# RWKV loop of a two-block kernel: products that need no state issued earlier, wider streams, and another buffer for one gate sum

### What does this kernel compute?

```python
def step(state, inp):
    r_t, w_t, k_t, v_t, kk_t, a_t = inp
    sa = jnp.einsum('bhvk,bhk->bhv', state, -kk_t)
    state = (state * w_t[:, :, None, :] + sa[..., None] * (kk_t * a_t)[:, :, None, :]
             + v_t[..., None] * k_t[:, :, None, :])
    return state, jnp.einsum('bhvk,bhk->bhv', state, r_t)
...
_, out = lax.scan(step, state0, (tm(r), tm(decay), tm(k), tm(v), tm(kk), tm(a)))
```

### Which lines change?

- z is now two runs of eight matmuls into a PSUM bank of the other kind (`tp`): `G` times `v` (`z_begin`), which needs no state, is issued at the end of the round before; `w_a2` times the state follows when the state is there. The accumulation is opened by the first matmul of a bank and not by each pair.
- The output is cut in the same way: `w_r2` times the old state is issued ahead of the wait for the copy of z, into a `tp` bank that stays open until `G` times `v` closes it at the end of the round.
- The two products with 128x128 stationaries (`within` and `w_kb2` times `v`) stream 128 columns for each stationary in place of 64 (the last of each eight still 64). The second half of such a stream falls on the columns that the next matmul of the eight opens anew and overwrites.
- ScalarE's order follows: `w_a2` is spread as soon as z is done, `w_t2` and `w_r2` after u, `w_b2` after `within`, with a signal after each.
- One gate sum, (1, 8), which rides in layer 0, goes to buffer "t" instead of "a", and the load of layer 0's gates waits for (0, 10) in its place.

The diff without its context elsewhere:

```diff
         SUMS = [((0, 8), "a"), ((0, 9), "t"), ((0, 10), "a"), ((0, 11), "t"), ((1, 4), "a"), ((1, 0), "b"), ((1, 5), "t"),
-                ((1, 8), "a"), ((1, 6), "a"), ((1, 7), "t"), ((1, 1), "a"), ((1, 2), "p"), ((1, 3), "a"),
+                ((1, 8), "t"), ((1, 6), "a"), ((1, 7), "t"), ((1, 1), "a"), ((1, 2), "p"), ((1, 3), "a"),
                 ((1, 9), "a"), ((1, 10), "a"), ((1, 11), "a")]
...
-                pool.wait_ge(sem("g_out_a"), summing[l, 11].read[1] if l else summing[1, 8].read[1])
+                pool.wait_ge(sem("g_out_a"), summing[l, 11 if l else 10].read[1])
...
 
-                def both_heads(owner, rows, products):
-
-                    bank = begin(owner)
+                def by_pair(bank, rows, lhs, rhs, start=range(8), stop=range(8)):
+
                     for hp in range(8):
-                        terms = products(hp)
-                        for j, (lt, rhs) in enumerate(terms):
-                            mm = pe.matmul(bank[rows, hp * B_D:(hp + 1) * B_D], lt, rhs, start=(j == 0), stop=(j == len(terms) - 1))
-                    mm.then_inc(sem("unit_full"), E.up("unit_full"))
+                        r = rhs(hp)
+                        mm = pe.matmul(bank[rows, hp * B_D:hp * B_D + r.free_size()], lhs(hp), r, start=hp in start, stop=hp in stop)
+                    return mm
 
                 flat = lambda v: v.rearrange("p a b -> p (a b)") if len(v.shape) == 3 else v.rearrange("p a b c -> p (a b c)")
+                w_ar_flat = view(18720, 8 * NRC * 2 * RC)
 
                 def within(c):
-                    both_heads("dve_free", full, lambda hp: [(flat(w_b2[:, hp]), flat(w_ar[:, hp, c]))])
+                    by_pair(begin("dve_free"), full, lambda hp: flat(w_b2[:, hp]), lambda hp: w_ar_flat[:, (hp * NRC + c) * B_D:(hp * NRC + c + min(2, 8 - hp)) * B_D]) \
+                        .then_inc(sem("unit_full"), E.up("unit_full"))
 
                 pe.wait_ge(sem("bd_ready"), E.due("bd_ready"))
                 within(0)
@@ -1391,25 +1393,47 @@
                 for c in range(2):
                     for t in range(TT):
                         mem_kv(1, c, t)
+
+                def z_begin(c):
+
+                    pe.wait_ge(sem(f"kbv_in{c % 2}"), 96 * (c // 2 + 1))
+                    pe.wait_ge(sem("G_ready"), E.due("G_ready"))
+                    bank = tp_bank("tp_free")[1]
+                    mm = by_pair(bank, low, lambda hp: flat(w_G[c % 2][low, 0, hp]), lambda hp: w_v[c % 2][low, hp],
+                                 start=range(1), stop=() if c else range(7, 8))
+                    return bank, mm
+
+                z_bank, mm = z_begin(0)
+                mm.then_inc(sem("z_full"), E.up("z_full"))
                 for c in range(NRC):
                     G, v, old = w_G[c % 2], w_v[c % 2], w_st[c % 2]
-                    pe.wait_ge(sem(f"kbv_in{c % 2}"), 96 * (c // 2 + 1))
-                    pe.wait_ge(sem("G_ready"), E.due("G_ready"))
                     if c:
                         pe.wait_ge(sem("st_ready"), E.due("st_ready"))
                         pe.wait_ge(sem("bd_ready"), E.due("bd_ready"))
-                    both_heads("dve_free", low, lambda hp: ([(flat(w_a2[:, hp]), old[:, hp])] if c else []) + [(flat(G[low, 0, hp]), v[low, hp])])
+                        by_pair(z_bank, low, lambda hp: flat(w_a2[:, hp]), lambda hp: old[:, hp], start=(), stop=range(7, 8)) \
+                            .then_inc(sem("z_full"), E.up("z_full"))
+                    pe.wait_ge(sem("bd_ready"), E.due("bd_ready", 1 if c else 2))
+                    n, o_bank = tp_bank("act_tp")
+                    o_banks.append(n)
+                    if c:
+                        by_pair(o_bank, low, lambda hp: flat(w_r2[:, hp]), lambda hp: old[:, hp],
+                                start=range(1), stop=())
                     pe.wait_ge(sem("zu_ready"), E.due("zu_ready"))
-                    pe.wait_ge(sem("bd_ready"), E.due("bd_ready"))
-                    both_heads("dve_free", high, lambda hp: [(flat(w_t2[low, hp]), w_z[low, hp * B_D:(hp + 1) * B_D])])
+                    by_pair(begin("dve_free"), high, lambda hp: flat(w_t2[low, hp]), lambda hp: w_z[low, hp * B_D:(hp + 1) * B_D]) \
+                        .then_inc(sem("unit_full"), E.up("unit_full"))
                     if c < NRC - 1:
+                        if c:
+                            pe.wait_ge(sem("bd_ready"), E.due("bd_ready"))
                         within(c + 1)
                     pe.wait_ge(sem("zu_ready"), E.due("zu_ready"))
                     if c < NRC - 1:
-                        both_heads("dve_free", full, lambda hp: [(flat(w_kb2[c % 2][:, hp]), v[:, hp])])
-                    if c:
-                        pe.wait_ge(sem("bd_ready"), E.due("bd_ready"))
-                    both_heads("act_free", low, lambda hp: ([(flat(w_r2[:, hp]), old[:, hp])] if c else []) + [(flat(G[:, 1, hp]), v[:, hp])])
+                        by_pair(begin("dve_free"), full, lambda hp: flat(w_kb2[c % 2][:, hp]), lambda hp: v[:, hp:min(hp + 2, 8)].rearrange("p h d -> p (h d)")) \
+                            .then_inc(sem("unit_full"), E.up("unit_full"))
+                    by_pair(o_bank, low, lambda hp: flat(G[:, 1, hp]), lambda hp: v[:, hp], start=() if c else range(1),
+                            stop=range(7, 8)) \
+                        .then_inc(sem("y_full"), E.up("y_full"))
+                    if c < NRC - 1:
+                        z_bank, _ = z_begin(c + 1)
...
-                def bd_ready():
+                def spread_done(name):
                     act.wait_ge(sem("act_step"), E.cnt["act_step"])
-                    act.nop().then_inc(sem("bd_ready"), E.count("bd_ready"))
+                    act.nop().then_inc(sem(name), E.count(name))
 
                 def spread_b(c):
                     spread(lambda o: w_b2[ks[o], :, :, o], lambda o: w_bk[ks[o], :, c])
@@ -2171,39 +2195,43 @@
                     spread(lambda o: w_t2[RC * o:RC * o + RC, :, o], lambda o: w_tt[RC * o:RC * o + RC, 8 * c:8 * c + 8])
 
                 spread_b(0)
-                bd_ready()
+                spread_done("bd_ready")
                 skip("unit_full", 2 * NRC)
                 skip("unit_full", 1)
                 for c in range(2):
                     for t in range(TT):
                         mem_kv(1, c, t)
                 spread_b(1)
+                spread_done("bd_ready")
                 act.wait_ge(sem("rwkv_in"), 16 * 7)
                 spread_t(0)
-                bd_ready()
+                spread_done("bd_ready")
                 for c in range(NRC):
                     round_hi(g_out.q0 + c)
                     if c < NRC - 1:
-                        skip("unit_full", 3)
+                        act.wait_ge(sem("z_full"), E.due("z_full"))
+                        spread(lambda o: w_a2[ks[o], :, o], lambda o: w_ar[ks[o], :, c + 1, 0])
+                        spread_done("bd_ready")
+                        skip("unit_full", 1)
                         act.wait_ge(sem("unit_full"), E.seen["unit_full"])
-                        spread(lambda o: w_a2[ks[o], :, o], lambda o: w_ar[ks[o], :, c + 1, 0])
-                        bd_ready()
                         spread_t(c + 1)
+                        spread(lambda o: w_r2[ks[o], :, o], lambda o: w_ar[ks[o], :, c + 1, 1])
+                        spread_done("bd_ready")
+                        skip("unit_full", 1)
                         if c < NRC - 2:
+                            act.wait_ge(sem("unit_full"), E.seen["unit_full"])
                             spread_b(c + 2)
-                        bd_ready()
+                            spread_done("bd_ready")
                         skip("unit_full", 1)
                     else:
-                        skip("unit_full", 2)
+                        skip("unit_full", 1)
                         root(B_H)
                     if c >= 2:
                         act.wait_ge(sem(f"o_out{c % 2}"), E.due(f"o_out{c % 2}", 32))
-                    f(w_o[0:2 * RC, c % 2], take("unit_full")[0:2 * RC, :], ACT.Copy).then_inc(sem("act_free"), E.up("act_free"))
+                    act.wait_ge(sem("y_full"), E.due("y_full"))
+                    f(w_o[0:2 * RC, c % 2], tp[o_banks[c]][0:2 * RC, :], ACT.Copy).then_inc(sem("act_tp"), E.up("act_tp"))
                     act.wait_ge(E.last_sem(), E.last_count())
                     act.nop().then_inc(sem("o_ready"), E.count("o_ready"))
-                    if c < NRC - 1:
-                        spread(lambda o: w_r2[ks[o], :, o], lambda o: w_ar[ks[o], :, c + 1, 1])
-                        bd_ready()
                 y_at = lambda k0: lambda t, k, n: feat_e.at(k0 + k, n, slice(t * P, (t + 1) * P))
                 hi_parts(TT, B_W, y_at(0))
                 root(2 * B_H, B_H)
@@ -3466,8 +3494,11 @@
                     tt(o, o, hb[:, t, K0:K0 + B_W], ALU.mult).then_inc(sem("src_ready"), E.up("src_ready"))
                     after()
 
```

(7 more changed lines are left out.)

### What does the profiler show before the change?

How to read it: one execution, slowest core, us unless ns; L and a number is a source line. 1 busy time by engine, 2 the same in 40 slices (tenths; PEclk the granted TensorE clock), 3 DMA queues, 4 the chain that set the end, 5 groups by cost and what they waited for, 6 DMA issues and landing times. The chain is left out here.

```text
span 4110.9 us, 49395 instructions
## 1 busy us (share of the span) xinstructions
PE 3870.7 (94%) x19697; PEld 3104.5 (76%) x19697; DVE 2492.2 (61%) x3538; ACT 1665.4 (41%) x2298; POOL 152.1 (4%) x244
## 2 busy tenths in 40 slices
PE   5799999999999999898899999999989889999998
PEld 2588877787887886447777888888877778888887
DVE  5877776577776665753655554555494565544554
ACT  4223222424434443412345543544443455534543
POOL 2000000100000010022100000000000000000000
PEclk8899999999999999996799999999989999999999
DMA  9556554154863675332345655665634546666664
GB/s 355 207 187 201 189 187 157 72 178 150 270 195 104 218 220 165 113 132 82 110 154 155 186 191 185 186 188 189 227 134 134 184 127 186 185 194 188 185 200 159
DMA packets 352559, 722.09 MB, mean 176 GB/s; under 512 B 24064, under 2 KB 26436, under 8 KB 347488
## 3 DMA queue, kind: packets, MB, share of 16 engines
q1 hardware_dynamic: 331872, 637.74, 49.5%
q0 software_dynamic: 18784, 79.22, 5.6%
q10 hardware_dynamic: 1696, 2.26, 0.2%
HBM read 689.34 MB, written 26.37 MB: 174 GB/s over the span
## 5 line engine op out<-in xcount | busy, mean ns | idle before, releaser
L2432 DVE TENSOR_TENSOR ring_r<-ring,ring_r 128x1024 fp32r<-128x1024 f32 (+1 forms) x984 | 1188.4, 1218 | 1089.9 <-ACT ring_r L1630 1076.0
L1630 ACT ACTIVATE ring_r<-ring 128x1024 fp32r<-128x1024 f32 (+1 forms) x984 | 1031.4, 1055 | 1648.0 <-DMA ring<-in_w_in 428.2
L946 PE MATMUL acc<-ring_r,feat_hi 128*128 128x512 f32 x5120 | 1594.1, 393 | 27.4 <-DVE feat_lo L2481 13.9
L946 PEld LDWEIGHTS acc<-ring_r,feat_hi 128*128 128x128 f32 x5120 | 962.5, 189 | 234.2 <-issue 20.2
L946 PE MATMUL acc<-ring_r,feat_lo 128*128 128x512 f32 x2560 | 1001.7, 391 | 0.0
L946 PE MATMUL acc<-ring_r,hid_t_hi 128*128 128x512 f32 x2048 | 631.4, 389 | 0.0
L946 PEld LDWEIGHTS acc<-ring_r,feat_lo 128*128 128x128 f32 x2560 | 483.5, 189 | 102.0
L946 PEld LDWEIGHTS acc<-ring_r,hid_t_hi 128*128 128x128 f32 x2048 | 383.6, 188 | 79.4
L946 PE MATMUL acc<-ring_r,hid_t_lo 128*128 128x512 f32 x1024 | 398.5, 389 | 0.0
L946 PE MATMUL acc<-ring_r,feat_e_hi 128*128 128x512 f32 (+1 forms) x1088 | 331.6, 388 | 17.8 <-DVEq L2526 9.5
L946 PEld LDWEIGHTS acc<-ring_r,feat_e_hi 128*128 128x128 f32 x1088 | 204.2, 191 | 59.0 <-issue 12.9
(11 more groups left out here) (496 smaller groups left out, 3359.6 us busy)
## 6 DMA issues: line engine op xcount, KB each, us to landing
ring<-in_ffn_up SPq DMA_DIRECT2D x256, 512.0 KB, 3.7
ring<-in_ffn_down SPq DMA_DIRECT2D x256, 512.0 KB, 3.6
ring<-in_w_mod SPq DMA_DIRECT2D x192, 512.0 KB, 4.9
ring<-in_w_in SPq DMA_DIRECT2D x176, 512.0 KB, 4.0
ring<-in_w_out SPq DMA_DIRECT2D x64, 512.0 KB, 3.9
ring<-in_even_w_in SPq DMA_DIRECT2D x64, 512.0 KB, 4.5
ring<-in_xattn_wkv SPq DMA_DIRECT2D x32, 512.0 KB, 4.4
ring<-in_even_w_out SPq DMA_DIRECT2D x32, 512.0 KB, 3.7
```

Of the source, the lines that this page charges most:

```text
L946: mm = pe.matmul(bank[0:l.shape[-1], 0:width], l, r, start=(kk == 0 and j == 0), stop=(kk == g.kt - 1 and j == len(terms) - 1))
L1630: f(ring_r[:, slot, 0, 0:kt, 0:width], ring[:, slot, 1, 0:kt, 0:width], ACT.Copy) \
L2432: tt(lo, raw, hi, ALU.subtract).then_inc(sem("w_lo"), E.up("w_lo"))
```

### How long did it take before?

| what | value |
|---|---|
| median of 3 runs | 4107.5 us (4106.0 to 4114.41) |
| the profiled execution's own time | 4112.67 us |
| its span | 4110.9 us |
| TensorE matmul busy | 3870.7 us (94% of the span) |
| VectorE, ScalarE busy | 2492.2 us (61%), 1665.4 us (41%) |
| granted TensorE clock, mean | 0.954 |
| matmuls of line 1380 (the loop's products) | 848 instructions, 1807.4 to 2005.2 us |

### Did it help?

Change in run time: -1.4%.

| what | before | after |
|---|---|---|
| median | 4106.75 us (4105.03 to 4114.41, 4 runs) | 4050.91 us (4049.32 to 4058.65, 4 runs) |
| ratio to before | | 0.9864, 95% interval 0.9853 to 0.9876 |
| span of the profiled execution | 4110.9 us | 4056.9 us |
| TensorE matmul busy | 3870.7 us | 3824.6 us |
| granted TensorE clock, mean | 0.954 | 0.962 |

A forecast was written before the change was run, and what follows sets the result against it. The prediction took TensorE, slowed by its clock, to bound the RWKV loop. Seven rounds going from 17 to 9 us, less 14 us given back, meant 42 us off: 4066 us, range 4046 to 4097.

The forecast's parts named there:

- TensorE's clock made the rounds long: RWKV loop: rounds 16.99 us apart because the groups with 128x128 stationaries run at 0.50, over 200 ns an instruction.
- The estimate for such a round: RWKV loop at clock 1.00: two groups of 1.8, four of about 1.0, about 0.2 of wait, z_begin hidden: 9 us.
- z gains nothing from the clock: z in each round, alternating 64x64 and 128x64 stationaries: gains nothing from the clock, 3.90 us for 31 instructions at 1.00.
- the added columns are almost free: Two groups with 128x128 stationaries: twice the columns per load almost free; opposite case 100 ns in some 230 instructions, 23 us.
- the wider streams would bring the higher clock: Rounds of the loop: TensorE, streaming through the two widened groups without gaps, keeps a clock of 1.00.
- cutting z into runs and issuing part early: z and the wait for its copy: 0.83 us plus about 0.5 us a round at the old clock, some 10 us in all.
- VectorE's work between the rounds: Bonus and normalisation, until now hidden behind the rounds: gives back about 10 us of the gain.
- the climb of the clock: TensorE's clock rising in the loop: gives back a few us, part of the 14 taken off the gain.
- The loop's gain: RWKV loop: 7 rounds of 17 us become 7 of 9, less 14: 42 us off.

### Why the prediction came out on the right side, and which step failed

The prediction forecast 4066 us with a range of 4046 to 4097; measured were 4050.91 us. The main cause of the gain is that TensorE's products in the loop became faster: over six rounds the granted clock rose from 0.61 to 0.92 and the stretch fell from 104.65 to 67.15 us. The single edit that gave most, by the medians, is that z, the first product of each round, is no longer issued as alternating pairs of a 64x64 and a 128x64 stationary. With the products of z and of the output put into uniform runs and nothing else changed, the old kernel went from 4110.35 to 4078.13 us, ratio 0.9923 (0.9905 to 0.9941), more than half of the whole change's 0.9864.

- **That TensorE's clock made the rounds long: held.** Before, the groups with 128x128 stationaries ran at a granted clock of 0.50; after, at 1.00, the first of them takes 1.93 us in place of 3.60, and a round with nothing in its way 8.94 us in place of 16.99. The estimate for such a round was 9 us. The stretches that don't mix levels show 0.50 or 1.00, which is 1.2 or 2.4 GHz. The Trainium skill has the same two levels ("TensorE: Matmul & The Clock Gate", Part 1: The HAM clock gate).
- **That z gains nothing from the clock: wrong.** It was read from z at 1.00 alone, 3.90 us for 31 instructions. In a round of the kernel before that was at 0.50 throughout, z took 6.13 us for 31. It gained about a third, where the groups with 128x128 stationaries gained half.
- **That the added columns are almost free: held.** At 1.00 the `within` group took 1.93 us for 18 instructions with 64 columns and with 128, and at 0.50 3.60 us for 17 both times. That is 107 and 212 ns an instruction. The Trainium skill's formula for loading weights ("TensorE: Matmul & The Clock Gate", LDWEIGHTS) makes an estimate of 107 ns for 128 columns: the trace agrees at 1.00, and at 0.50, where it is twice as long, the measurement decides. The loads of these groups in the traces go with that: 32 of them kept the loading side busy for 3.6 us in a round at 1.00 and for 6.9 us in one at 0.50, nearly all of the two groups' time.
- **That the wider streams would bring the higher clock, and that cutting z into runs and issuing part early was worth only some 10 us: this step failed.** The uniform runs alone gave 32 us, three times that term. They took z from 123 to 62 ns an instruction at a clock of 1.00, and the mean clock of the six rounds from 0.61 to 0.84 with 64-column streams. The term was sized at the old clock, and what it did to the clock was left out. The wider streams alone gave 22 us (0.9949, 0.9931 to 0.9967): the clock rose to 0.80, and the rounds were still 13.3 to 16.0 us. Both edits together gave 38 us (0.9906), so they overlap, and the intervals of the two alone do so a little too. That the wider streams help the clock held by these figures. With all of the change but them the kernel took 4068.36 us (0.9894, 0.9871 to 0.9918, which just touches the whole change's 0.9853 to 0.9876), and in its trace TensorE once ran 31 us without a wait at 0.50. With the runs alone, too, two rounds of six fell to about 0.65 with no wait over 0.83 us. That the wider streams bring the clock by themselves is what failed.
- **What the early issue was worth.** With everything of the change but the early issue the kernel took 4059.01 us, ratio 0.9875 (0.9857 to 0.9893), an undisturbed round 10.02 us against 8.94. The times don't separate it from the full change; the traces put it at about 1 us a round, and part of that vanishes under VectorE's work.
- **That VectorE's work between the rounds (the bonus, a further term of the output, and the normalisation) would give back some 10 us and the climb of the clock a few, 14 in all: held in size.** Six rounds of 8.94 us would be 53.6 us; they took 67.15, 13.5 more. In 7.65 us of that TensorE waited for VectorE; the rest, 5.9 us, is slower work, most of it in the two rounds at 0.84 and 0.72. Each of these two follows a wait for a bonus (1.92 us the first time). That the wait lowered the clock is not shown, as without the early issue a wait of 2.12 us was followed by a round at 1.00.
- **The sum left out the gate sum.** The other buffer for it was changed in the same diff and given no term. Alone it took the kernel from 4110.28 to 4099.33 us (0.9973): VectorE had waited 17.1 us for a DMA to empty the buffer, TensorE 7.1 us behind it. These 11 us are most of the distance between 4066 and 4051.

The loop's gain was forecast at 42 us and was 44.6 in the profile. That this is so close is in part luck: the sum took a clock near 1.00 as the work of the wider streams, and these alone gave half of it.

What stays open: why mixing the two shapes slows z, and what decides the clock in a round. At a clock of 1.00 z with mixed shapes took 123 ns an instruction. The output, whose products alternate in the same way and open their accumulation by pairs too, but with two kinds of one shape, took 59 ns; that points to the mix of shapes. The Trainium skill ("TensorEngine Tiling (Array Packing)", Tiling Modes, Key Properties) states that a change of tiling mode drains the engine, while another tile of the same mode does not. The runs agree with that, but no record shows the drain itself.

### What carries over to other kernels?

Where small matmuls of different stationary shapes accumulate into one bank, issue all of one shape and then all of the other, and compare the pace (stretch over count) with that of a uniform group at the same clock: z took about twice the output's time at 0.50 (198 against 104 ns an instruction) and at 1.00 (123 against 59). Size a removed stall or slow stretch on TensorE with the clock in it: read the granted clock of the work behind it as well. And a buffer that is reused while its last content still waits to leave stops whatever else its engine does; look for one long wait on an engine that isn't the bottleneck.

### What did the runs show of the hardware that was not expected?

- Alternating 64x64 and 128x64 fp32 stationaries cost about twice the time of two uniform runs: z took 123 ns an instruction in the old kernel with wider streams, and 61 ns with uniform runs added, both at a clock of 1.00. Alternating two 128x64 stationaries, as the output does, cost nothing (59 ns).
- The clock fell without an idle TensorE: in the old kernel with wider streams it was at 1.00 through z and at 0.52 in the `within` group that follows, with one wait of 0.83 us between. With uniform runs and the same wait it stayed at 1.00 in some rounds and fell in others (to a mean of 0.65 and 0.64 in two of six).
- A TensorE that waits for nothing did not get the higher clock by that: with all of the change but the wider streams it ran 211 instructions in 31.02 us, with no wait between them, at 0.50.
